# Block products of a 2x2 scheme for the down products of a perceptron, seven per 1024 features

### What is the reference?

```python
def sq_relu_mlp(h, w1, w2):
    return jnp.square(jax.nn.relu(h @ w1)) @ w2

        h = h + sq_relu_mlp(rmsnorm_2(h, norm_mlp_g[i]), mlp_w1[i], mlp_w2[i]).astype(h.dtype)
    return rmsnorm_2(h, final_norm_g)
```

### What does the change do?

The second weights of a group and the group's rows are each taken as 2x2 blocks: halves of the 1024 features, halves of the 512 tokens, halves of the 1024 columns. Seven block products of 512 features, 256 tokens and 512 columns stand where eight did, each in two units of 12 products of 128x512, and their factors are blocks or sums of blocks. VectorE forms eight sums of weight parts and eight of row parts per group, in place. Rows are split per product now. Two pairs of banks hold the running sums, and VectorE adds a pair to x after every product. In all groups but the last, products three to six (counted from zero) alternate with the next group's first four up units. ScalarE forms the square; GpSimd has nothing to do in this stage. The norm at the end takes its tiles in another order.

```diff
+SEVEN = (
+    ((0, 0), (0, 0), 0, True, (0, 0)),
+    ((0, 1), (1, 0), 1, True, (0, 0)),
+    ((0, 0), None, 0, False, (1, 0)),
+    ((1, 0), (0, 1), 1, True, (1, 1)),
+    ((0, 0), (0, 0), 0, False, (1, 1)),
+    ((0, 1), (1, 1), 1, False, (1, 0)),
+    ((1, 1), (1, 0), 0, False, (0, 1)),
+)
+DOWNS = 2 * len(SEVEN)
+SUMS_AT = {
+    ("u", 4): (("s", 0), ("t", 0), ("t", 1)), ("u", 5): (("s", 1), ("t", 2)), ("u", 6): (("t", 3), ("t", 4)),
+    ("u", 7): (("s", 2), ("t", 5)), ("d", 0): (("s", 3),), ("d", 1): (("s", 4), ("t", 6)),
+    ("d", 2): (("s", 5), ("t", 7)), ("d", 3): (("s", 6),), ("d", 4): (("s", 7),),
+}
+WEIGHT_SUMS = (None, None, 3, 1, 7, 5, None)
+ROW_SUMS = (None, None, 3, 1, 5, None, 7)
+def mlp_units(groups):
+    units = [("u", 0, i) for i in range(KD)]
+    for g in range(groups):
+        units += [("d", g, i) for i in range(6)]
+        if g + 1 == groups:
+            units += [("d", g, i) for i in range(6, DOWNS)]
+        else:
+            for i in range(4):
+                units += [("u", g + 1, i), ("d", g, 6 + 2 * i), ("d", g, 7 + 2 * i)]
+            units += [("u", g + 1, i) for i in range(4, KD)]
+    return units
...
+    LAST = GROUPS - 1
     h_parts = m.h4_parts
-    up = (m.arena("up_hi", [P, KD, T], 64, F32R), m.arena("up_lo", [P, KD, T], 80, F32R))
     bufs = m.mlp_bufs
     NB = len(bufs)
+    rows = m.arena("mlp_relu2", [P, KD, T], 64)
+    row_bufs = [[m.arena(f"mlp_rows_{n}{b}", [P, 2, T // 2], 80 + 4 * b + off, F32R) for n, off in (("hi", 0), ("lo", 2))]
+                for b in range(4)]
     r = m.arena("mlp_relu", [P, 2, T], 112)
-    sq = m.arena("mlp_relu2", [P, 2, T], 116)
...
+    def slab(g, j):
+        return S_MLP + 4 * g + j
+    def block(g, half_of, j):
+        n, f = half_of
+        return m.ring[:, slot_of(slab(g, 2 + n)), 4 * f + 2 * j:4 * f + 2 * j + 2, :]
+    def row_block(half_of, j):
+        if half_of is None:
+            return spare[:, 2 * j:2 * j + 2, :]
+        f, t = half_of
+        return rows[:, 4 * f + 2 * j:4 * f + 2 * j + 2, t * (T // 2):(t + 1) * (T // 2)]
+    def weight_source(unit):
+        kind, g, i = unit
+        if kind == "u":
+            return slab_part(m, slab(g, i // 4), i % 4, False)
+        return block(g, SEVEN[i // 2][0], i % 2)
+    def buffer_of(unit):
+        return [shaped(b, unit[0] == "d") for b in bufs[at[unit] % NB]]
+    def row_buffer(g, i):
+        return row_bufs[(DOWNS * g + i) % 4]
+    def emptied(g, p):
+        return 7 * g + p - 1 if p >= 2 else 7 * g - p
+    def freed(s):
+        g, j = divmod(s - S_MLP, 4)
+        last = (("u", g, 3), ("u", g, 7), ("d", g, 11), ("d", g, 13))[j]
+        return w_lo, at[last] + 1 - AHEAD
...
+        @block_of_engines.tensor
...
+            def down(g, i, t):
+                hi, lo = buffer_of(("d", g, i))
+                _, _, pair, anew, _ = SEVEN[i // 2]
+                rh, rl = row_buffer(g, i)
+                tok = slice(t * P, (t + 1) * P)
+                for k in range(2):
+                    for n, (a, b) in enumerate(((rh, hi), (rh, lo), (rl, hi))):
+                        mm = pe.matmul(bank[:, 4 + 2 * pair + t, :], a[:, k, tok], b[:, k, :],
+                                       start=(anew and i % 2 == 0 and k == 0 and n == 0),
+                                       stop=(i % 2 == 1 and k == 1 and n == 2), skip_group_check=True)
+                return mm
+            def ready(q, g, i):
                 pe.wait_ge(w_lo, q + 1 - AHEAD)
...
+                pe.wait_ge(row_lo, DOWNS * g + i + 1)
...
+            for q, (kind, g, i) in list(enumerate(units))[AHEAD:]:
+                if kind == "u":
+                    pe.wait_ge(w_lo, q + 1 - AHEAD)
...
+                elif g < LAST or i < DOWNS - 2:
+                    ready(q, g, i)
+                    if i % 2 == 0 and i // 2 + 7 * g >= 2:
+                        pe.wait_ge(added, 2 * emptied(g, i // 2))
+                    down(g, i, 0)
+                    down(g, i, 1).then_inc(used, 1)
+            ready(NQ - 2, LAST, DOWNS - 2)
+            ready(NQ - 1, LAST, DOWNS - 1)
+            pe.wait_ge(added, 2 * (7 * LAST + 5))
+            down(LAST, DOWNS - 2, 0)
+            down(LAST, DOWNS - 1, 0).then_inc(tile_done, 1)
+            down(LAST, DOWNS - 2, 1).then_inc(used, 1)
+            down(LAST, DOWNS - 1, 1).then_inc(used, 1)
...
+            def leading_rows(g, i):
+                of, j = SEVEN[i // 2][1], i % 2
+                if ROW_SUMS[i // 2] is None:
+                    act.wait_ge(squared, KD * g + 4 * of[0] + 2 * j + 2)
+                else:
+                    act.wait_ge(row_sums, 8 * g + ROW_SUMS[i // 2] + j)
+                act.activation(row_buffer(g, i)[0][:, :, :], row_block(of, j), ACT.Copy).then_inc(row_hi, 1)
...
+            def square(g, i):
+                u = KD * g + i
+                act.wait_ge(relu, u + 1)
+                if g:
+                    act.wait_ge(row_lo, DOWNS * (g - 1) + (9, 10, 13, 14)[i // 2])
+                act.activation(rows[:, i, :], r[:, u % 2, :], ACT.Square).then_inc(squared, 1)
...
+            for q, (kind, g, i) in enumerate(units):
+                act.wait_ge(used, q + 1)
+                if kind == "u":
+                    u = KD * g + i
                     if u >= 2:
                         act.wait_ge(squared, u - 1)
                     act.activation(r[:, u % 2, :], bank[:, u % 4, :], ACT.Relu).then_inc(relu, 1)
-                if q + NB < NQ:
-                    leading(q + NB)
-                if n is None:
-                    act.wait_ge(squared, u + 1)
-                    act.activation(up[0][:, u % KD, :], sq[:, u % 2, :], ACT.Copy).then_inc(up_hi, 1)
...
-        @block.gpsimd
-        def _(pool):
-            for u in range(GROUPS * KD):
-                pool.wait_ge(relu, u + 1)
-                if u >= 2:
-                    pool.wait_ge(up_lo, u - 1)
-                pool.tensor_tensor(sq[:, u % 2, :], r[:, u % 2, :], r[:, u % 2, :], ALU.mult).then_inc(squared, 1)
-        @block.vector
...
+            def rest(unit):
+                hi, lo = buffer_of(unit)
+                dve.wait_ge(w_hi, at[unit] + 1 - AHEAD)
+                dve.tensor_tensor(lo, weight_source(unit), hi, ALU.subtract).then_inc(w_lo, 1)
+            def rest_rows(g, i):
+                hi, lo = row_buffer(g, i)
+                dve.wait_ge(row_hi, DOWNS * g + i + 1)
+                dve.tensor_tensor(lo[:, :, :], row_block(SEVEN[i // 2][1], i % 2), hi[:, :, :], ALU.subtract).then_inc(row_lo, 1)
...
+            def weight_sum(g, n):
+                kind, j = divmod(n, 2)
+                b11, b12, b21, b22 = [block(g, h, j) for h in ((0, 0), (1, 0), (0, 1), (1, 1))]
+                if kind == 0:
+                    slab_wait(dve, m, slab(g, 3))
+                    ins = dve.tensor_tensor(b12, b22, b12, ALU.subtract)
+                elif kind == 1:
+                    dve.wait_ge(weight_sums, 8 * g + 1 + j)
+                    dve.wait_ge(w_lo, split_done(g, j))
+                    ins = dve.tensor_tensor(b11, b12, b11, ALU.add)
+                elif kind == 2:
+                    dve.wait_ge(weight_sums, 8 * g + 3 + j)
+                    dve.wait_ge(w_lo, split_done(g, 2 + j))
+                    ins = dve.tensor_tensor(b21, b21, b11, ALU.subtract)
+                else:
+                    dve.wait_ge(weight_sums, 8 * g + 5 + j)
+                    dve.wait_ge(w_lo, split_done(g, 4 + j))
+                    ins = dve.tensor_tensor(b11, b22, b11, ALU.subtract)
+                ins.then_inc(weight_sums, 1)
+            def row_sum(g, n):
+                kind, j = divmod(n, 2)
+                a11, a12, a21, a22, z = [row_block(h, j) for h in ((0, 0), (1, 0), (0, 1), (1, 1), None)]
+                if kind == 0:
+                    dve.wait_ge(squared, KD * g + 2 * j + 2)
+                    ins = dve.tensor_tensor(a21, a11, a21, ALU.subtract)
+                elif kind == 1:
+                    dve.wait_ge(squared, KD * g + 2 * j + 6)
+                    dve.wait_ge(row_sums, 8 * g + 1 + j)
+                    ins = dve.tensor_tensor(z, a22, a21, ALU.subtract)
+                elif kind == 2:
+                    dve.wait_ge(row_sums, 8 * g + 3 + j)
+                    dve.wait_ge(row_lo, DOWNS * g + j + 1)
+                    ins = dve.tensor_tensor(a11, z, a11, ALU.add)
+                else:
+                    dve.wait_ge(row_sums, 8 * g + 5 + j)
+                    dve.wait_ge(row_lo, DOWNS * g + j + 3)
+                    ins = dve.tensor_tensor(a12, a12, z, ALU.subtract)
+                ins.then_inc(row_sums, 1)
+            def add(g, p, t):
+                _, _, pair, _, (half, n) = SEVEN[p]
+                o = x[:, 2 * half + t, n * COLS:(n + 1) * COLS]
+                count = 2 * (7 * g + p) + t
+                if count >= 2:
+                    dve.wait_ge(added, count - 1)
+                dve.tensor_tensor(o, o, bank[:, 4 + 2 * pair + t, :], ALU.add).then_inc(added, 1)
...
```

(205 more changed lines are left out.)

### Where does the old version spend its time?

How to read it: one execution, slowest core, us unless ns; L and a number is a source line. 1 busy time by engine, 2 the same in 40 slices (tenths; PEclk the granted TensorE clock), 3 DMA queues, 4 the chain that set the end, 5 groups by cost and what they waited for, 6 DMA issues and landing times. The chain is left out here.

```text
span 1772.7 us, 25242 instructions
## 1 busy us (share of the span) xinstructions
PE 1646.5 (93%) x10830; PEld 1186.8 (67%) x10830; DVE 755.4 (43%) x1145; ACT 547.1 (31%) x982; POOL 113.8 (6%) x96
## 2 busy tenths in 40 slices
PE   4999998989885999999999979999989999999998
PEld 1777887767763443444434368887777888888886
DVE  3424223879744122122221386754537633333333
ACT  3311222752441111111011243324466332313142
POOL 0011000000000000000000002211230020101010
PEclk9999999998996999999999989999999999999999
DMA  9211211127229999999999942210002162222201
GB/s 362 91 48 48 95 48 49 47 89 295 94 112 369 417 430 426 431 429 431 430 430 429 415 153 95 95 48 1 4 4 84 45 228 95 95 96 94 95 1 48
DMA packets 64839, 323.32 MB, mean 182 GB/s; under 512 B 6396, under 2 KB 10828, under 8 KB 50008
## 3 DMA queue, kind: packets, MB, share of 16 engines
q1 hardware_dynamic: 64728, 321.71, 45.5%
HBM read 315.41 MB, written 6.29 MB: 181 GB/s over the span
## 5 line engine op out<-in xcount | busy, mean ns | idle before, releaser
L1794 PE MATMUL bank<-ring,xinT 128*64 128x512 f32 x544 | 120.0, 594 | 1.7 <-ACT slot_affinity L1872 1.7
L618 DVE TENSOR_TENSOR in_w_lo<-ring,in_w_hi 128x1024 fp32r<-128x1024 f32 x32 | 42.8, 1336 | 172.5 <-ACT in_w_hi L580 172.5
L3116 DVE TENSOR_TENSOR mlp_w_lo<-ring,mlp_w_hi 128x1024 fp32r<-128x1024 f32 x60 | 74.1, 1235 | 84.3 <-ACT mlp_w_hi L3061 84.3
L1794 PE MATMUL bank<-expert_slab,xinT 128*64 128x512 f32 x480 | 106.0, 594 | 0.0
L257 PE MATMUL bank<-h4T_hi,mlp_w_hi 128*128 128x512 f32 (+1 forms) x288 | 105.5, 366 | 0.3 <-PEq L2811 0.3
L257 PE MATMUL bank<-h4T_lo,mlp_w_hi 128*128 128x512 f32 (+1 forms) x288 | 105.3, 366 | 0.0
L257 PE MATMUL bank<-h4T_hi,mlp_w_lo 128*128 128x512 f32 (+1 forms) x288 | 105.3, 365 | 0.0
L3061 ACT ACTIVATE mlp_w_hi<-ring 128x1024 fp32r<-128x1024 f32 x60 | 63.4, 1056 | 117.6 <-PE bank L257 117.6
L257 PE MATMUL bank<-mlp_w_hi,up_hi 128*128 128x512 f32 x256 | 99.6, 389 | 0.0
L257 PE MATMUL bank<-mlp_w_lo,up_hi 128*128 128x512 f32 x256 | 99.6, 389 | 0.0
L257 PE MATMUL bank<-mlp_w_hi,up_lo 128*128 128x512 f32 x256 | 99.6, 389 | 0.0
(11 more groups left out here) (467 smaller groups left out, 3466.5 us busy)
## 6 DMA issues: line engine op xcount, KB each, us to landing
expert_slab<-w_down SPq DMA_DIRECT2D x19, 2048.0 KB, 20.6
ring<-w_gate SPq DMA_DIRECT2D x18, 2048.0 KB, 16.7
ring<-w_up SPq DMA_DIRECT2D x16, 2048.0 KB, 19.1
expert_slab<-w_up SPq DMA_DIRECT2D x16, 2048.0 KB, 18.5
ring<-mlp_w SPq DMA_DIRECT2D x15, 2048.0 KB, 8.3
expert_slab<-w_gate SPq DMA_DIRECT2D x14, 2048.0 KB, 15.5
ring<-w_down SPq DMA_DIRECT2D x13, 2048.0 KB, 19.3
ring<-w_ada SPq DMA_DIRECT2D x12, 2048.0 KB, 10.3
```

The source lines that it names most:

```text
L618: dve.tensor_tensor(lo, slab_part(m, s, i, by_rows), hi, ALU.subtract).then_inc(w_lo, 1)
L1794: mm = pe.matmul(bank[half * H:(half + 1) * H, b, :], xin[:, 4 * r + k, (e % 2) * H:(e % 2 + 1) * H], expert_slab(m, s)[:, k, half * COLS: ...
L3116: dve.tensor_tensor(lo, slab_part(m, s, i, n is not None), hi, ALU.subtract).then_inc(w_lo, 1)
```

### What were the times without the change?

| what | value |
|---|---|
| median of three runs | 1773.11 us |
| profiled execution, span | 1772.7 us |
| mean granted clock of TensorE | 0.974 |
| busy: TensorE, VectorE, ScalarE, GpSimd | 93%, 43%, 31%, 6% |

### What was expected?

TensorE, busy throughout the perceptron, was taken to set the time at 0.226 us per product. 1773.1 - 21.7 for 96 fewer products + 6 waiting in the last group + 3 in the others = 1760 us, range 1752 to 1769.

### What happened to the run time?

New time over old: 0.9897, so faster.

The changed kernel takes 1754.87 us (median of four runs, 1752.19 to 1758.61) where the kernel before took 1773.28 us beside it: a ratio of 0.9897, 95% interval 0.9882 to 0.9912. That is 18.4 us less; 1760 us in a range of 1752 to 1769 had been forecast. The profiled execution spans 1753.8 us, 18.9 us under the one before.

What follows compares the result with a forecast made beforehand.

Steps and rivals of the forecast that it cites:

- 96 products at 0.226 us are 21.7 us: Perceptron on TensorE: each group's down products fall from 192 to 168, 96 over four groups, saving 21.7 us.
- VectorE has little room in a group's first down units (12 products each), and up units of the next group between them let it catch up: First six down units: about 21.6 us of VectorE work against 16.3 us on TensorE; up units between, 5.4 us each.
- 0 to 2 us of TensorE waiting in each of the first three groups, 3 us in the sum: Three groups with up units between: TensorE waits 0 to 2 us each for VectorE, entered as +3 us.
- About 6 us of waiting in the last group: Last group, with no up units between: TensorE waits for VectorE's additions and splits, about 6 us.
- 2.61 us per down unit: VectorE's work per down unit: weight rest 1.235, row rest 0.692, half of two additions 0.683; TensorE takes 2.71 us.
- the third and the sixth pair's additions and splits: Last group: the two places where TensorE was to wait for VectorE, about 6 us in all.
- The block sums on VectorE are what stands against the gain: Sixteen block sums per group add to VectorE's work, about 1.2 us each for weights and 0.7 us for rows.
- ScalarE keeps up: Perceptron: ScalarE needs 1.06 us per weight block and about 0.63 us per row block, and keeps up.
- The tail after the last product stays alike: End of the kernel: the time after the last product does not change.
- The strongest way to the other side, 1777 us: VectorE's extra 5.3 us and a 1 us handover reach TensorE in every group, returning 25 us; slower overall: chance 0.07.
- both waiting terms: TensorE's waits for VectorE: 3 us over the first three groups and 6 us in the last.

### Why was the prediction right?

The main cause, stated outright: in the kernel before, TensorE works through the perceptron without a gap and so sets its time, and the change takes 96 of its products away. The kernel before with 96 down products left out, and nothing else touched, took 1752.79 us, and its stage (from the first up product over all 512 tokens to the last down product) shrank by 21.76 us, 0.2267 us for each product. The changed kernel with 96 products put back needed 326.20 us for the stage, to 0.01 us what the kernel before needs. The changed kernel keeps 18.4 of these 21.8 us (18.9 by the traces): it gives 2.2 us back in gaps of the last group and 0.6 us at the end. One thing is open: with the products put back the median was 1771.35 us, 2.6 us under the kernel before, though stage and end were alike in the two traces.

Point by point:

- *96 products at 0.226 us are 21.7 us.* Right, to a tenth (21.76 us). The price had been taken from start to start and not from the 389 ns of one product, which would have made 37 us. The Trainium skill, page "Perfetto Trace Analysis", Identifying the Most-Contended Engine, calls matmul busy time no good measure of how close one is to the limit, because the instructions are pipelined. These traces agree that it misleads (0.389 us long, 0.2267 us apart). The page also says that pipelined ones look smaller in a trace; here one is recorded longer than its distance to the next, and the measurement decides.
- *VectorE has little room in a group's first down units (12 products each), and up units of the next group between them let it catch up.* Right. With the up units of the next group moved out from between, the kernel took 1761.54 us, and each of the first three groups lost 1.9 us that it does not lose with them.
- *0 to 2 us of TensorE waiting in each of the first three groups, 3 us in the sum.* It was none: no gap in TensorE's stream up to 1721 us.
- *About 6 us of waiting in the last group.* This term was mis-sized: it was 2.2 us. What failed is the price that the prediction set on VectorE when it walked through the units. It took 2.61 us per down unit from durations (1.235, 0.692 and 0.683 us), while from start to start VectorE gives 1.14 us for 1024 columns and 0.60 us for 512, so 1.14 + 0.60 + 0.60 = 2.34 us. For the first six down units with their sums it had 21.6 us; from start to start it is 6 x 2.34 + 5 x 0.60 + 2 x 1.14 = 19.3 us, and in the last group VectorE did exactly that, from 1711.38 to 1730.68 us, without idling. An estimate, walked through the kernel's order from 1711.38 us on: at the prices from start to start TensorE waits 2.0 us in all, as measured without the 0.08 us behind each gap; at those by duration it waits 5.3 us. So the price explains most of the error. The prediction had used the right measure for TensorE and the wrong one for VectorE. The places, the third and the sixth pair's additions and splits, were at best half right: TensorE waited for the second product's additions most (1.50 us), for the third's (0.43) and before the last product for the last split (0.28).
- *The block sums on VectorE are what stands against the gain.* Right: with fourteen of a group's sixteen sums cut to a column, even without up units between, all gaps went and the stage took 304.44 us.
- *ScalarE keeps up.* Right where it counted: from 1711.38 to 1730.68 us VectorE waited for no leading part.
- *The tail after the last product stays alike.* Not quite: it grew by 0.6 us, from 7.5 to 8.1, as VectorE reaches the last additions late. It is 7.5 us again in the two changed kernels where VectorE had more room (with the products put back, and with the sums cut).
- *The strongest way to the other side, 1777 us.* It needed VectorE's lag to reach TensorE in every group at about 6 us. Even with no up units in between it reached 1.9 us in each of the first three groups.

With the terms as measured the sum is 1773.1 - 21.8 + 2.2 + 0 + 0.6 = 1754.1 us; the forecast of 1760 was 5 us above the measured 1754.87 because both waiting terms were too large, together by 6.8 us.

### What carries over to other kernels?

When an engine works without a gap, price an instruction by the distance of successive starts, and do so for every engine in the sum, the helpers as well. Trading products for sums on another engine paid here even where the sums crowded (1761.5 us against 1773.9), and paid more with the busy engine's other work spread between them (5.8 us of the stage). Look for gaps by starts too: a duration of 0.39 us where starts are 0.23 apart hides 0.16 us of each gap. A wait listed as 1.26 us had cost 1.42, with another 0.08 behind it.

### What did the runs show of the hardware that was not expected?

VectorE's instructions overlap: an f32 subtraction of 128x1024 is recorded as 1.21 us long, but the next one starts 1.14 us after it; for 128x512 it is 0.68 and 0.60 us. The Trainium skill, page "Vector Engine (DVE) Microarchitecture Reference", section 5.2, states 1.0417 ns per column plus about 75 ns per instruction for back-to-back instructions, measured on integer streams. By estimate that is 1.14 and 0.61 us, and the trace agrees, with f32.

TensorE's stream of products and weight loads is steady to a hundredth of a microsecond over 300 us: two kernels with unlike orders, factors and helpers both took 326.20 us for one count of products, and two others both 304.44 us for the smaller count, at a granted clock of 1.00 from 1445 to 1740 us in all four traces. Single runs of one kernel scatter far more: 7.7 us (1770.77 to 1778.5) for the kernel before.
